# A decoder layer on eight cores: K and V of the window heads in the first pass over x, and feed-forward weights in 2 MB transfers

**Trace summary.** One profiled execution on the slowest core, in us unless ns is written; L12 is line 12 of the kernel. 1 busy time (PEld: TensorE's weight loads), 2 busy tenths in 40 slices (PEclk: granted clock), 3 DMA queues, 4 the chain that ended last, 5 costly groups with the idle time before them and its releaser, 6 DMA issues.

```text
span 664.4 us, 6114 instructions; the slowest of 8 cores (656.4 to 664.4 us)
## 1 busy us (share of the span) xinstructions
PE 525.4 (79%) x2528; PEld 254.4 (38%) x2528; DVE 137.6 (21%) x277; ACT 119.6 (18%) x235; POOL 14.5 (2%) x28
## 2 busy tenths in 40 slices
PE   3799999999997799999998666666666666665663
PEld 2678886866686335543332111111111111111111
DVE  2665642165312734420000000000000000000002
ACT  4444231211224635421000000000000100000001
POOL 0000000000202300000000000000000000000000
PEclk9899999999999699999999999999999999999999
DMA  7999976688999999699999999999999999999991
GB/s 207 341 322 270 246 229 196 222 270 239 296 334 336 345 306 312 237 312 345 342 340 342 321 344 334 351 341 334 346 342 339 340 343 336 342 338 341 346 337 74
DMA packets 31960, 203.32 MB, mean 306 GB/s; under 512 B 3595, under 2 KB 4875, under 8 KB 9788
## 3 DMA queue, kind: packets, MB, share of 16 engines
q1 hardware_dynamic: 29756, 199.99, 90.3%
q10 hardware_dynamic: 2176, 2.94, 2.2%
HBM read 202.34 MB, written 2.67 MB: 309 GB/s over the span
## 4 chain that ended last, share of the span: by engine, by line
DMA 50%; PE 45%; POOL 1%; DVE 1%; ACT 1%; issue 0%; SPq 0%; DVEq 0%
PE bank L1108 43%; DMA raw_prob<-w_ff 10%; DMA raw<-w_ff 10%; DMA raw_x<-w_down 5%; DMA raw<-w_down 5%; DMA raw_block<-w_down 5%; DMA raw_prob<-w_down 5%; DMA raw_kv_c<-w_down 5%; DMA bias<-bias_scratch 2%; DMA raw<-w_kv 2%; PE bank L1254 2%; POOL bias L653 1%; DMA raw<-x_t 1%; ACT prob L708 0%; DVE w_lo L882 0%
## 5 line engine op out<-in xcount | busy, mean ns | idle before, releaser
L1108 PE MATMUL bank<-x_lo,w_hi 128*128 128x512 f32 (+1 forms) x224 | 86.5, 386 | 13.7 <-DVE w_lo L916 10.4
L1108 PE MATMUL bank<-raw,x_g 128*64 128x512 f32 x320 | 74.6, 600 | 25.9 <-DMA raw<-w_ff 25.9
L1108 PE MATMUL bank<-x_hi,w_lo 128*128 128x512 f32 (+1 forms) x224 | 84.9, 379 | 0.0
L1108 PE MATMUL bank<-x_hi,w_hi 128*128 128x512 f32 (+1 forms) x224 | 84.7, 378 | 0.0
L1108 PE MATMUL bank<-raw,h_act 128*64 128x512 f32 x160 | 38.7, 605 | 23.1 <-DMA raw<-w_down 23.1
L1108 PEld LDWEIGHTS bank<-x_lo,w_hi 128*128 128x128 f32 x224 | 43.1, 192 | 26.2 <-DVE w_lo L916 10.9
L1080 DVE TENSOR_TENSOR h_act<-silu,bank 128x256 f32<-128x256 f32 x11 | 4.6, 421 | 223.1 <-ACT silu L846 223.1
L1108 PEld LDWEIGHTS bank<-raw,x_g 128*64 128x64 f32 x320 | 20.8, 136 | 76.1 <-DMA raw<-w_ff 43.7
L1108 PEld LDWEIGHTS bank<-x_hi,w_lo 128*128 128x128 f32 x224 | 43.1, 192 | 7.9 <-issue 0.2
L1108 PEld LDWEIGHTS bank<-x_hi,w_hi 128*128 128x128 f32 x224 | 42.9, 192 | 8.0
L882 DVE TENSOR_TENSOR w_lo<-raw,w_hi 128x1536 fp32r<-128x1536 f32 (+1 forms) x14 | 23.5, 1681 | 53.0 <-ACT w_hi L671 53.0
(11 more groups left out here) (184 smaller groups left out, 505.0 us busy)
## 6 DMA issues: line engine op xcount, KB each, us to landing
raw<-w_ff SPq DMA_DIRECT2D x40, 1024.0 KB, 33.5
raw<-w_down SPq DMA_DIRECT2D x20, 1024.0 KB, 33.9
raw<-w_q SPq DMA_DIRECT2D x14, 1024.0 KB, 11.9
raw_prob<-w_ff SPq DMA_DIRECT2D x13, 1024.0 KB, 33.5
raw<-w_out SPq DMA_DIRECT2D x10, 1024.0 KB, 16.9
raw<-w_kv SPq DMA_DIRECT2D x12, 768.0 KB, 15.2
raw_v<-w_ff SPq DMA_DIRECT2D x8, 1024.0 KB, 30.0
raw_x<-w_ff SPq DMA_DIRECT2D x8, 1024.0 KB, 32.2
```

Source lines behind the costliest of these rows:

```text
L1108: return nc.tensor.matmul(dst, lhs, rhs, start=start, stop=stop, skip_group_check=True)
```

**Timings so far.**

- time, median of 3 runs: 666.41 us (664.96 to 701.46)
- profiled execution, its own time: 666.2 us
- its span, slowest core (6): 664.4 us
- spans of the eight cores: 656.4 to 664.4 us
- PE busy: 525.4 us, 79%
- DVE, ACT, GpSimd busy: 21%, 18%, 2%
- moved by DMA: 203.32 MB, mean 306 GB/s
- chain that ended last: DMA 50%, PE 45%

**Computes.**

```python
h = rms_norm(x, norm_mix)                        # x: 512 x 2048, float32
proj = h @ w_in + b_in
q_a, k_c, v_c, k_s, v_s, k_w, v_w, g_a, q_b, k_b, v_b = split_columns(proj)
o_a = nsa_attention(q_a, k_c, v_c, k_s, v_s, k_w, v_w, sigmoid(g_a), tbl_a, ...)   # compressed, selected, window
o_b = swa_sink_attention(q_b, k_b, v_b, sinks, tbl_b)       # window 128, with sinks
x = x + concatenate([o_a, o_b]) @ w_out          # w_out: 2048 x 2048
h = rms_norm(x, norm_ffn)
x = x + (silu(h @ w_gate) * (h @ w_up)) @ w_down # 2048 x 5632, 5632 x 2048
return rms_norm(x, norm_final)
```

**Change tried.** K_b and V_b move from the second pass over x to the first, with one matmul for the two products that share the high part of the weights, banks and the order of the K/V outputs are laid out anew, the gate unit comes before the last `kv` unit, the bias loads come before the first `out` unit, and from feed-forward block 3 on, two units are loaded by one transfer of 2 MB with 16 KB per partition into two adjoining places.

```diff
@@ schedule()
         unit("kv", 0, part)
         if part == 1:
             steps.append(("save_table", 0))
+        if part == 3:
+            steps.append(("copy_first", 0))
+        if part:
+            unit("b", part - 1)
+        if part == 3:
+            steps.append(("spread", 0))
+            steps.extend([("kv_out", n) for n in (1, 2, 0)])
         unit("kv", 1, part)
...
-        if part == 2:
-            steps.append(("spread", 0))
-    steps.extend([("kv_out", n) for n in (0, 1, 2, 3, 4, 5)])
+    steps.append(("turn_rstd", 0))
+    steps.extend([("kv_out", n) for n in (3, 4, 5)])
+    unit("b", 3)
+    steps.extend([("kv_out", n) for n in (K_B, V_B)])
 
     unit("kv", 2, 0)
-    steps.append(("turn_rstd", 0))
     unit("kv", 3, 0)
-    unit("b", 0)
+    steps.append(("turn_v", 0))
...
     for part in range(4, 8):
         unit("q", 1, part)
+    unit("gate", 0)
+    steps.extend([("q_scale", 1), ("gate_scale", 0)])
     unit("kv", 3, 3)
-    steps.extend([("q_scale", 1), ("kv_out", K_B), ("turn_v", 0), ("kv_out", V_B), ("turn_v", 1), ("q_turn", 1),
-                  ("hidden", 0), ("kv_out", K_W + 1), ("kv_out", V_W), ("turn_v", 2),
-                  ("kv_out", V_W + 1)])
-    unit("gate", 0)
-    steps.extend([("gate_scale", 0), ("turn_v", 3), ("hidden", 1), ("gate_fold", 0), ("turn_v", 4),
+    steps.extend([("turn_v", 1), ("turn_v", 2), ("q_turn", 1), ("gate_fold", 0),
+                  ("hidden", 0), ("kv_out", K_W + 1), ("kv_out", V_W), ("turn_v", 3),
+                  ("kv_out", V_W + 1), ("hidden", 1), ("turn_v", 4),
                   ("turn_hidden", 0), ("compressed", 0), ("turn_hidden", 1), ("compressed", 1)])
@@ the stream of loads and its places
+PAIRED = {w for w, of in enumerate(UNITS) if w % 2 == FIRST_FF % 2 and
+          (of[0] == "ff" and of[1] >= 3 or of[0] == "down" and of[1] < FF_TILES - 4)}
-BIAS_UNIT, LAST_IN_OUT, OWN_UNIT = 10, 9, ("ff", 1, 7)
+BIAS_UNIT, LAST_IN_OUT, OWN_UNIT = 0, 9, ("ff", 1, 7)
...
-           **{place: KV_END + 0.6 for place in W_PLACES + [PROB_PLACE, OUT_PLACE]},
+           **{place: KV_END + 0.6 for place in W_PLACES + [PROB_PLACE]},
+           OUT_PLACE: step_at("unit", UNIT_AT["kv", 2, 3]) + 0.6,
...
+        if load[0] == "w" and load[1] in PAIRED:
+            at, other = min(PLACE_PAIRS, key=lambda pair: max(free[i] for i in pair))
+            second = ("w", load[1] + 1)
+            slot[load], before[load], ready[load] = at, last.get(at), max(free[at], free[other])
...
@@ sync: one transfer for two units
+                if load[0] == "w" and load[1] in PAIRED:
+
+                    other = LAST_IN_RAW["w", load[1] + 1]
+                    if other:
+                        sp.wait_ge(*freed(other))
+                    else:
+                        for free in LATE_FREE[RAW_SLOT["w", load[1] + 1]]:
+                            sp.wait_ge(*free)
+                    of = UNITS[load[1]]
+                    src = w_ff[KT // 4 * of[1] + of[2] // 2] if of[0] == "ff" else w_down[of[1] // 2]
+                    sp.dma_start(both(load), src).then_inc(raw_in[RAW_SLOT[load]], 16)
+                    continue
@@ gpsimd
+                if q == 0:
+                    pool.wait_ge(*x_free(3))
@@ vector, kv_out
+                    elif n in (K_B, V_B):
+                        then(nc.vector.tensor_copy(kv_tile(n), kv_cell(n)))
+                        then(nc.vector.tensor_tensor(kv_tile(n), kv_tile(n), banks[kv_bank(n)][:, SWA_KEYS:2 * SWA_KEYS],
+                                                     ALU.add))
@@ tensor, b_unit
                 for i in range(KT // B_UNITS):
                     for c in range(2):
-                        dst, cs = kv_cell(K_B + c), slice(P * c, P * (c + 1))
-                        mm(dst, wh[:, i, cs], x_lo[part][:, i, SWA_FIRST:], part == 0 and i == 0 and c == 0, False)
-                        mm(dst, wl[:, i, cs], x_hi[part][:, i, SWA_FIRST:], False, False)
-                        done = mm(dst, wh[:, i, cs], x_hi[part][:, i, SWA_FIRST:], False, part == B_UNITS - 1 and
-                                  i == KT // B_UNITS - 1)
+                        bank, cs = banks[kv_bank(K_B + c)], slice(P * c, P * (c + 1))
+                        mm(bank[:, 0:2 * SWA_KEYS].rearrange("p (a t) -> p a t", a=2), wh[:, i, cs],
+                           x_parts[part][:, :, i, SWA_FIRST:], part == 0 and i == 0, False)
+                        done = mm(bank[:, 0:SWA_KEYS], wl[:, i, cs], x_hi[part][:, i, SWA_FIRST:], False,
+                                  part == B_UNITS - 1 and i == KT // B_UNITS - 1)
```

More of the change, by code:

```diff
@@ L159, in schedule @@
     unit("kv", 3, 1)
-    unit("b", 1)
     steps.append(("blocks", 0))
@@ L167, in schedule @@
     unit("kv", 3, 2)
-    unit("b", 2)
     steps.append(("blocks", 1))
@@ L173, in schedule @@
     unit("kv", 2, 3)
-    unit("b", 3)
     steps.extend([("kv_out", n) for n in (V_S, V_S + 1, K_W)])
@@ L220 @@
                 for n in range(KV_TILES)}
-V_TILES = [V_S, V_S + 1, V_B, V_W, V_W + 1]
+V_TILES = [V_B, V_S, V_S + 1, V_W, V_W + 1]
 def splits_after():
@@ L280, in last_unit_of @@
 def last_unit_of(part):
-    return max(UNIT_AT["kv", 2, part], UNIT_AT["kv", 3, part], UNIT_AT["b", part])
+    return max(UNIT_AT["kv", 2, part], UNIT_AT["kv", 3, part])
 KV_C_PLACE = RING
@@ L306 @@
            BIAS_B_PLACE: step_at("attend", N_SWA // 2) + 1}
-CLOSED_AT = {TABLE_PLACE: step_at("turn_v", 0), Q_PLACE: step_at("q_scale", 0), **{place: step_at("hidden", 0) + 0.2 for place in HEAD_PLACES},
+CLOSED_AT = {TABLE_PLACE: step_at("turn_v", 1), Q_PLACE: step_at("q_scale", 0), **{place: step_at("hidden", 0) + 0.2 for place in HEAD_PLACES},
              TURNED_PLACE: ATTENTION, PROB_PLACE: ATTENTION, OUT_PLACE: step_at("unit", UNIT_AT["out", LAST_IN_OUT]) + 0.2}
+PLACE_PAIRS = [(i, i + 1) for i in range(0, RING, 2)] + [tuple(HEAD_PLACES), tuple(W_PLACES), tuple(V_PLACES),
+                                                          tuple(BLOCK_PLACES), tuple(PROB_PLACES[:2]), tuple(PROB_PLACES[2:])]
 def places():
@@ L314, in places @@
     now = min(free.values())
-    slot, turn, before, ready = {}, {}, {}, {}
+    slot, turn, before, ready, turns = {}, {}, {}, {}, {}
     for load in STREAM:
+        if load[0] == "w" and load[1] in PAIRED:
+            at, other = min(PLACE_PAIRS, key=lambda pair: max(free[i] for i in pair))
+            second = ("w", load[1] + 1)
+            slot[load], before[load], ready[load] = at, last.get(at), max(free[at], free[other])
+            slot[second], before[second], ready[second] = other, last.get(other), ready[load]
+            turns[at] = turns.get(at, 0) + 1
+            turn[load] = turn[second] = turns[at]
+            free[at] = free[other] = USED_AT[second] + 0.5
+            last[at], last[other] = load, second
+            continue
+        if load[0] == "w" and load[1] - 1 in PAIRED:
+            continue
         open_to = [i for i in free if USED_AT[load] < closed.get(i, len(SCHEDULE))]
@@ L321, in places @@
         slot[load], before[load], ready[load] = at, last.get(at), free[at]
-        turn[load] = 1 + (turn[last[at]] if at in last else 0)
+        turns[at] = turns.get(at, 0) + 1
+        turn[load] = turns[at]
         free[at], last[at] = USED_AT[load] + 0.5, load
@@ L411, in build @@
         X_SIZE = 2 * UNIT_KT * SEQ
-        x_hi = [place(f"x_hi{i}", [P, UNIT_KT, SEQ], X_AT + X_SIZE * i, F32R) for i in range(4)]
-        x_lo = [place(f"x_lo{i}", [P, UNIT_KT, SEQ], X_AT + X_SIZE * i + UNIT_KT * SEQ, F32R) for i in range(4)]
+        x_parts = [place(f"x_parts{i}", [P, 2, UNIT_KT, SEQ], X_AT + X_SIZE * i, F32R) for i in range(4)]
+        x_hi, x_lo = ([x[:, half, :, :] for x in x_parts] for half in range(2))
         for i, at in enumerate(HEAD_PLACES):
@@ L436, in build @@
         assert K_T + (FF_TILES + KT + 4) * OWN + 2 * BANK <= Q_S
+        raw_both = {}
+        for pair, at in ((HEAD_PLACES, X_AT), (W_PLACES, PARTS_AT + UNIT), (V_PLACES, Q_S), (BLOCK_PLACES, X_AT + X_SIZE),
+                         (PROB_PLACES[:2], MASKS_AT), (PROB_PLACES[2:], MASKS_AT + 2 * UNIT)):
+            raw_both[pair[0]] = place(f"raw_both{pair[0]}", [P, 2 * UNIT], at)
         squares = k_t[:, :, :, :].rearrange("p a b t -> p (a b t)")
@@ L464, in slot, with both @@
             at = RAW_SLOT[load]
+            if load[0] == "w" and load[1] in PAIRED:
+                return both(load)[:, 0:UNIT]
+            if load[0] == "w" and load[1] - 1 in PAIRED:
+                return both(("w", load[1] - 1))[:, UNIT:]
             return raw[:, at, :] if at < RING else raw_extra[at][:, :]
+        def both(load):
+            at = RAW_SLOT[load]
+            return raw[:, at:at + 2, :].rearrange("p a c -> p (a c)") if at < RING else raw_both[at][:, :]
         def arrived(load):
-            return raw_in[RAW_SLOT[load]], 16 * RAW_TURN[load]
+            first = (load[0], load[1] - 1) if load[0] == "w" and load[1] - 1 in PAIRED else load
```

(88 more changed lines are left out.)

**Predicted.** The prediction took the weight stream, DMA fully busy at 340 GB/s from 300 to 486 us, to set the end. 666.4 less 8 us (earlier attention) less 4 us (longer rows) gave 654.4 us, range 642 to 666.

**Outcome.** The kernel now needs 1.3% more time.

| | before | with the change |
|---|---|---|
| median, timed in turns (4 runs each) | 665.68 us | 675.63 us |
| ratio, 95% interval | | 1.0131 (1.009 to 1.0172) |
| profiled execution, slowest core's span | 664.4 us | 674.5 us |
| spans of the eight cores | 656.4 to 664.4 us | 663.3 to 674.5 us |

The change makes the kernel slower by 1.3%, 8.7 us of 665.7 by the ratio, where 654.4 us was forecast. The ratios with an interval leave out executions in which the cores of one half of the chip (0 to 3, or 4 to 7) ran clearly longer at a lower clock; where too few are left, medians of all executions stand without an interval, with the slowest of cores 4 to 7 beside them, and in the last profile such cores (0 and 1) are left out. The first four experiments ran on a second chip, on which the kernel before took 680.1 us.

What follows compares the result with a forecast made beforehand.

Steps and rivals of the forecast that it cites:

- The 8 us of earlier attention: Weight queue before 300 us: follows earlier attention through 5.6 us of late stall plus 2 to 3 us more lead.
- the 4 us of longer rows: Feed-forward weight loads: 16 KB rows, about half the traffic, gain up to 3%, 9 us; taken as 4 us.
- The weight stream sets the end, at 340 GB/s: From 300 to 486 us DMA is fully busy; only moving bytes before 300 us or a higher rate gains time.
- The b units gain 1 to 3 us from fewer matmuls: K_b and V_b work: three groups of matmuls, 8.8 us each of overlapping records, become two, worth 1 to 3 us.
- Attention comes 8 to 9 us earlier: Head of attention: bias loads issued ahead of all out weights and gate work taken off; attention 8 to 9 us earlier.
- The stream follows by filling its late stall: Load queue at 260 to 280 us, share 0.72: the 5.6 us lost there can be regained when attention comes earlier.
- The way to the other side: Out weights wait behind early bias loads: up to 28 us, less 5.6 slack, less 8 gained, 680 us; slower by over 2%: 0.06.
- the place that opens earlier for the out weights: OUT_PLACE, ahead of attention: opens earlier and gives the load queue another 1 MB (3 us) of lead.

Runs made afterwards that it cites:

- The first four experiments: Against the kernel before (680.1 us): whole change with 1 MB transfers 689.2; 2 MB transfers alone 680.0; whole change with own split buffers 684.6; both edits 682.8 us.

**Why the prediction was wrong.**

The main cause of the 1.3% loss: K_b and V_b in the first pass over x make PE wait for split weights. The weights are split into a high and a low part in two buffers used by turns. The matmuls for one part of K_b and V_b (a b unit) keep PE busy for 2.2 us, but the split for the long K/V unit after it takes 3.3 us and cannot start before the K/V unit ahead has left the buffer. Timed again on another chip the change cost 0.85%. There, with buffers of their own for three of the four b units and nothing else altered, the kernel went from 1.0085 to 0.9992 of the kernel before, 6.3 us of 672.9.

That explains the loss, but not all of the distance to the forecast: with the splits cured the kernel is as fast as before, where a gain of 12 us was forecast. The 8 us of earlier attention and the 4 us of longer rows failed by themselves.

Point by point:

- *The weight stream sets the end, at 340 GB/s; only what happens before 300 us, or a higher rate, moves the time.* Held. In both kernels the stretch from 300 to 486 us is fully busy at 340 GB/s. By 300 us the cores had moved 2.6 MB less than before the change (270.6 instead of 279.4 GB/s, mean of eight cores), 7.7 us at that rate, and the spans are 8.6 us longer in the mean.
- *The b units gain 1 to 3 us from fewer matmuls.* As a gain right: with two products in one matmul a b unit has 16 matmuls instead of 24. By the distances of their starts the four units took 10.7 us of PE before (96 matmuls at 0.111) and 9.1 after (32 pairs at 0.285), 1.5 us less. This is the step that failed and turned the result into a loss, by what it left out: it priced the b work and not the place it was moved to. In the second pass, units that need no split lie between the b unit and the next split, so nothing waited there. With the change PE waits 1.18, 1.18 and 1.87 us in the first pass, on all eight cores, where the kernel before has no wait between 30 and 120 us. At the start of the second pass it waits again, 1.96 us on the slowest core, mostly because ScalarE has three K/V outputs ahead of the split. That makes 6.2 us. Behind the third wait PE ran at the lower clock for a while (granted clock 0.53 from 90 to 93 us): the K/V unit there took 10.3 us (90.15 to 100.45), where the same unit took 8.7 us with the waits gone (82.05 to 90.73, in the kernel with own split buffers), 1.6 us. With the second unit starting 1.2 us later than on the slowest core before, and the gate unit (1.1 us) now ahead of the K/V end, less 1.5 us, that makes 8.6 of the 9.5 us by which the K/V work ends late. The 1.2 us are a difference between two cores and not an effect of the change: in the mean of all eight, the second unit starts at 25.2 us before and at 24.9 after.
- *Attention comes 8 to 9 us earlier, since the bias arrives earlier.* Failed: it came 6.4 us later, 9.5 us by the late K/V work less 3.1 us. The early bias did arrive: it was issued at 181.47 us instead of 196.69, and its masks were finished at 209.9 us instead of 221.9. But from the K/V end to the first 512-column scores the kernel went only from 33.4 to 30.3 us. What fills that time with the change is work that had run beside the bias: two blocks of matmuls of 7.14 and 6.91 us (from 202.67 and from 212.15 us in the chain of waits) and a chain of short steps between PE, ScalarE and VectorE. The bias was the last to be waited for, by only about 3 us, so that is all it was worth. The low clock stayed too: 0.67 between 220 and 240 us, 0.69 before.
- *The stream follows by filling its late stall.* The stall shrank (share 0.72 to 0.94 between 260 and 280 us), but the queue had lost time earlier: 0.24 between 100 and 120 us, where it was 0.68 before, when PE was late to free places.
- *16 KB rows raise the rate, 4 us.* Failed: no effect. With these transfers alone in the kernel before, the ratio was 0.9999 (0.9978 to 1.0021). The 333 against 340 GB/s from which the gain was worked out was no cost per row. The Trainium skill, "DMA: Bandwidth & Descriptors", section Specifications, gives about 358 GB/s as one core's share of HBM, and its section Bandwidth says that this share holds when both cores of a pair stream. By that the rows would not matter, and the trace agrees: from 300 to 486 us all eight cores moved 340 to 342 GB/s in the kernel before, 340 to 342 with the change and 341 to 344 with the 2 MB transfers alone. No run here streams with one core of a pair at rest, so the cause itself is not shown.
- *The way to the other side, slower by the queue stopping at the bias loads, 680 us.* The sign was right and the mechanism wrong: the bias was issued at 181.47 us, 0.1 us after the load ahead of it. The chance of 0.50 for a result within 2% did hold it; the range from 642 to 666 did not.

Where the rest went: with own buffers for three b units the K/V work still ended about 2.7 us later than in the kernel before (197.2 against 194.5 us, cores 2 to 5, two chips). The wait of 3.16 us at the start of the second pass, which those buffers do not touch, and the gate unit's 1.1 us, less 1.5 us of matmuls, are 2.8 us. The head of the attention gives about as much back (3.1 us), so that the time is that of the kernel before. No run took that wait away, so this account is from profiles and not from an experiment.

What is open: what the place that opens earlier for the out weights is worth was not tried alone. The tail from the residual sum to the end was 2.5 us longer on the slowest core, but 1.2 us in the mean of eight, which may be spread between executions.

**What to carry to other kernels.**

When a short unit is moved between long ones that share a ring of two buffers, price the ring first: the next fill takes as long as it takes (here 3.3 us) and starts when the unit ahead leaves, so the unit in between has to last that long (here 2.2 us), or it needs a buffer of its own. Where a stream sets the end, look at how many bytes have moved when it becomes the limit: here a PE late by 8.4 us at the K/V end had freed places late, and 7.7 us of stream were missing at 300 us. Before paying for the removal of the last wait in a chain, find the second to last: the bias, 14.49 us in the chain, was worth 3.1 us. And when the DMA engines are fully busy already, compare rates from stretches of equal kind before paying for larger rows.

**What the runs showed of the hardware.**

Arrivals of 2 MB instead of 1 MB lower TensorE's clock, and in the kernel before that cost no time. With 1 MB transfers PE works in bursts of 8 matmuls (1.94 us) with idle gaps of about 1.2 us, and from 300 to 486 us it was granted 0.99 to 1.00 on all cores of the kernel before. With 2 MB ones it works in bursts of 16 with gaps of 0.7 to 2.8 us (400 to 450 us of the slowest core), and was granted 0.92 to 0.95 with the change. Of two kernels on one chip that differ by this alone, both with own split buffers, cores 4 to 7 were granted 0.95 with 1 MB and 0.91 with 2 MB. The two levels are 1.2 and 2.4 GHz. A burst of 16 matmuls at 2.4 GHz takes 3.65 us (granted clock 1.00, 408.3 to 412.0 us); others take 5.35 us, and the granted clock over one of them is 0.68 (414.2 to 419.6 us), so PE fell to the lower level in some of the bursts and was back at 2.4 GHz in most.

```profile
408.33 3.65 PE bank L1183 x16
...
414.23 5.35 PE bank L1183 x16
```

The Trainium skill, "TensorE: Matmul & The Clock Gate", section "HAM oscillation — how this bites in real kernels", describes the extreme of this: bursts of matmuls that are shorter than the DMA wait behind them start at half clock every time. Here the bursts are longer than the gaps, and the trace shows the lower clock in some of them only: 0.92 from 300 to 655 us on the slowest core. The kernel with the 2 MB transfers alone took 679.96 us beside 680.07, so it is free there, where the stream is the limit.

A wait can cost more than its length. After the 1.87 us of idleness ahead of the sum of squares the granted clock stayed at 1.00 on four cores of one execution, and the next unit took 8.7 us; on the other four it fell (0.53 to 0.78 from 90 to 93 us), and the same unit took 10.2 to 10.3 us. The clock is not lost after every wait of this length: behind the 1.96 us at 105 us the slowest core was granted 1.00.
